# Reciprocal roots through logarithm and exponential, the group norm's variances inside a value product, and experts taken in pairs

### What does this kernel compute?

```
kk = heads(k * k_k)
kk = kk / jnp.maximum(jnp.sqrt(jnp.sum(kk * kk, axis=-1, keepdims=True)), 1e-12)
...
y = ((y - mean) * lax.rsqrt(var + R_GN_EPS)).reshape(b, s, R_WIDTH)
y = y * ln_w + ln_b
y = (y + bonus.reshape(b, s, R_WIDTH)) * g
...
# for every expert e, on the tokens that chose it
u = x_pad[tok] @ w1[e] + b1[e]                      # 1024 -> 2048
glu = jnp.minimum(u[:, :D_FF], SWIGLU_LIMIT)
lin = jnp.clip(u[:, D_FF:], -SWIGLU_LIMIT, SWIGLU_LIMIT)
act = glu * jax.nn.sigmoid(SWIGLU_ALPHA * glu) * (lin + 1.0)
y = act @ w2[e] + b2[e]                             # 1024 -> 1024
```

### What does the change do?

- The reciprocal root in the normalisation of k: ScalarE takes the logarithm and then exp(-0.5 x) of the clamped sum of squares, where before ScalarE took the square root and VectorE the reciprocal.
- The group norm's root is done in the same way. Its variance products run half way through the last value product (`av`, 2), and VectorE's part of the stage stands ahead of that product, with the gain, the shift, the bonus and the output gate folded beforehand.
- Experts go in pairs: both first products, then both second products, the transposes, gathers and scatters spread between them. The pieces are loaded in that order. The activation and its input have two buffers.
- The early buffers hold expert 0's second weights, and are filled once more with pieces 18 and 19 of the new order, the last two of expert 3's first product.

```diff
-         ("gn", 0), ("av", 2), ("gn2", 0), ("attn_s", 2), ("gates", (1, 0)), ("gates", (1, 1)), ("gates", (1, 2)),
+         ("gn", 0), ("gn2", 0), ("av", 2), ("attn_s", 2), ("gates", (1, 0)), ("gates", (1, 1)), ("gates", (1, 2)),
...
-AHEAD = 2
+AHEAD = {8: (0, 0), 9: (1, 0), 18: (0, 1), 19: (1, 1)}
...
+        def number(j, s):
+            return 2 * PIECES * (j // 2) + (4 * (j % 2) + s if s < 4 else 8 + 2 * (j % 2) + s - 4)
+        def numbered(m):
+            j, n = 2 * (m // (2 * PIECES)), m % (2 * PIECES)
+            return (j + n // 4, n % 4) if n < 8 else (j + (n - 8) // 2, 4 + n % 2)
         def place(g, j, s):
-            m = PIECES * j + s
-            return m if isinstance(g, int) and GROUP * PIECES * g + m < SLOTS else m - AHEAD
+            m = number(j, s)
+            return m - sum(1 for a in AHEAD if not isinstance(g, int) or g or a < m)
         def piece_slot(g, j, s):
@@ -335,13 +344,13 @@
         def is_ahead(g, j, s):
-            return isinstance(g, int) and 0 <= PIECES * (GROUP * g + j) + s - SLOTS < AHEAD
+            return isinstance(g, int) and g == 0 and number(j, s) in AHEAD
...
-            def token_quarters(kind, idx, q0):
+            def token_quarters(kind, idx, q0, halfway=None):
...
                     else:
                         quarter_done[q] = (Filled(kind), ledger[(kind, (*idx, NT - 1))][1])
+                    if q == q0 + 1 and halfway:
+                        halfway()
...
+            def variances():
                 pe.wait_ge(S("gnsq_ready"), 1)
                 for half in range(2):
                     done(mm(claim("gv", half)[:, :], cc("jblk"), gnq[:, half * W:(half + 1) * W], start=True, stop=True), "gv")
             def az(kind, g):
-                token_quarters(kind, (g,), FIRST_QUARTER[(kind, g)])
+                token_quarters(kind, (g,), FIRST_QUARTER[(kind, g)], variances if (kind, g) == ("av", NG - 1) else None)
...
-            def expert(r, g, j):
-                k = n = r * E + GROUP * g + j
-                gq = r * QUADS + g
-                reached(pe, "act_ready", k)
+            def first_product(r, g, j):
+                k, gq = r * E + GROUP * g + j, r * QUADS + g
+                reached(pe, "expert_step", 4 * k - 2)
                 for s in range(4):
                     if s % 2 == 0:
                         pe.wait_ge(S("xg_evac"), r * HALVES + GROUP * g + j // 2 * 2 + 1 + s // 2)
@@ -912,28 +923,53 @@
                             if kc == KC - 1 and i == 0:
                                 ins.then_inc(S("u0_filled"), 1)
                     piece_used(ins, gq, j, s)
-                scatter(n, 0)
+            def turn_both(k):
                 for i in range(2):
                     pe.wait_ge(S("u_evac"), 2 * k + 1 + i)
                     turn_u(i)
+            def turn_gates(k):
                 pe.wait_ge(S("Gw_ready"), k + 1)
-                pe.wait_ge(S("gt_evac"), n + 1)
-                gather(r, g, j)
+                pe.wait_ge(S("gt_evac"), k + 1)
                 for t in range(NT):
                     ins = nc.tensor.transpose(GB[:, t * P:(t + 1) * P], Gw[:, t, :], ident)
                 ins.then_inc(S("gt_filled"), 1)
-                scatter(n, 1)
+            def second_product(gq, j, s, runs):
+                w = piece(pe, gq, j, 4 + s)
+                for c in runs:
+                    for half, hs in enumerate((LO, HI)):
+                        ins = mm(YB[hs, :], actT[j % 2][:, (2 * c + s) * CAP:(2 * c + s + 1) * CAP],
+                                 w[:, c * D + half * W:c * D + (half + 1) * W],
+                                 start=(s + c == 0), stop=(s + c == 4))
+                if runs[-1] == 3:
+                    piece_used(ins, gq, j, 4 + s)
+            def two_experts(r, g, j):
+                k, gq = r * E + GROUP * g + j, r * QUADS + g
+                first_product(r, g, j)
+                scatter(k, 0)
+                turn_both(k)
+                gather(r, g, j)
+                turn_gates(k)
+                scatter(k, 1)
+                first_product(r, g, j + 1)
                 pe.wait_ge(S("act_ready"), k + 1)
-                for s in range(2):
-                    w = piece(pe, gq, j, 4 + s)
-                    for c in range(4):
-                        for half, hs in enumerate((LO, HI)):
-                            ins = mm(YB[hs, :], actT[:, (2 * c + s) * CAP:(2 * c + s + 1) * CAP],
-                                     w[:, c * D + half * W:c * D + (half + 1) * W],
-                                     start=(s + c == 0), stop=(s + c == 4))
-                    piece_used(ins, gq, j, 4 + s)
+                second_product(gq, j, 0, range(4))
+                turn_both(k + 1)
+                second_product(gq, j, 1, range(4))
+                gather(r, g, j + 1)
+                pe.wait_ge(S("act_ready"), k + 2)
+                pe.wait_ge(S("y_evac"), k + 2)
+                second_product(gq, j + 1, 0, range(2))
+                scatter(k + 1, 0)
+                second_product(gq, j + 1, 0, range(2, 4))
+                scatter(k + 1, 1)
+                turn_gates(k + 1)
+                second_product(gq, j + 1, 1, range(4))
...
             def kkn(_):
+                for half in range(2):
+                    ps = filled(dve, "kn", half)
+                    drain(ts(tmp7[:, half * W:(half + 1) * W], ps[:, :], 1e-24, None, ALU.max), "kn")
                 drained(dve, "la", PAIRS - 1)
                 for p in range(PAIRS):
                     ins = v.tensor_tensor_scan(ch(cum)[:, p, :], cc("reset"), ch(sgw)[:, p, :], 0.0, ALU.mult, ALU.add)
                 ins.then_inc(S("cum_ready"), 1)
                 for half in range(2):
-                    drained(dve, "kn", half)
                     s = slice(half * W, (half + 1) * W)
-                    link(ts(tmp7[:, s], tmp7[:, s], 1e-12, None, ALU.max))
-                    link(v.reciprocal(tmp7[:, s], tmp7[:, s]))
-                    link(tt(kk[:, s], kk[:, s], tmp7[:, s], ALU.mult))
+                    dve.wait_ge(S("roots_ready"), 3 + half)
+                    ins = tt(kk[:, s], kk[:, s], tmp7[:, s], ALU.mult)
+                link(ins)
                 for p in range(PAIRS):
                     ins = ts(ch(tmp7)[:, p, :], ch(a_)[:, p, :], vcol("r_k_a", p), omka[:, p:p + 1], ALU.mult, ALU.add)
                 link(ins)
@@ -1253,20 +1291,18 @@
                 tt(gnq, gnd, gnd, ALU.mult).then_inc(S("gnsq_ready"), 1)
             def gn2(_):
-                for half in range(2):
-                    ps = filled(dve, "gv", half)
-                    s = slice(half * W, (half + 1) * W)
-                    drain(ts(gnr[:, s], ps[:, :], 1.0 / RD, GN_EPS, ALU.mult, ALU.add), "gv")
-                dve.wait_ge(S("gn_root"), 1)
-                link(v.reciprocal(gnr, gnr))
+                low_parts(FIRST_QUARTER[("av", NG - 1)] + QUARTERS)
+                for p in range(PAIRS):
+                    stt(ch(bv)[:, p, :], ch(bv)[:, p, :], vcol("r_ln_b", p), ch(g_)[:, p, :], ALU.add, ALU.mult)
+                for p in range(PAIRS):
+                    ins = ts(ch(g_)[:, p, :], ch(g_)[:, p, :], vcol("r_ln_w", p), None, ALU.mult)
+                link(ins)
+                link(tt(gnd, gnd, g_, ALU.mult))
+                dve.wait_ge(S("roots_ready"), 8)
                 link(tt(gnd, gnd, gnr, ALU.mult))
-                for p in range(PAIRS):
-                    ins = ts(ch(gnd)[:, p, :], ch(gnd)[:, p, :], vcol("r_ln_w", p), vcol("r_ln_b", p), ALU.mult, ALU.add)
-                link(ins)
-                link(tt(gnd, gnd, bv, ALU.add))
                 dve.wait_ge(S("pj_filled"), ledger[("pj", (2, KC - 1))][1])
-                tt(yT[:, :, :].rearrange("p a b -> p (a b)"), gnd, g_, ALU.mult).then_inc(S("yb_ready"), 1)
+                tt(yT[:, :, :].rearrange("p a b -> p (a b)"), gnd, bv, ALU.add).then_inc(S("yb_ready"), 1)
...
-                add_back(n, 0)
+                if j % 2 == 0:
+                    add_back(n, 0)
...
+                lin_, act_ = lin[j % 2], actT[j % 2]
                 dve.wait_ge(S("tu_filled"), 2 * k + 1)
+                if j % 2 == 0:
+                    products(dve, gq, j - 1, 5) if j else products(dve, gq - 1, GROUP - 1, 5)
                 own(biased(glu, TU, 0), 1)
                 ts(glu, glu, LIMIT, None, ALU.min).then_inc(S("glu_ready"), 1)
                 dve.wait_ge(S("tu_filled"), 2 * k + 2)
-                own(biased(lin, U0, 1), 2)
-                own(ts(lin, lin, LIMIT, -LIMIT, ALU.min, ALU.max), 3)
-                own(stt(lin, lin, 1.0, glu, ALU.add, ALU.mult), 4)
+                own(biased(lin_, U0, 1), 2)
+                own(ts(lin_, lin_, LIMIT, -LIMIT, ALU.min, ALU.max), 3)
+                own(stt(lin_, lin_, 1.0, glu, ALU.add, ALU.mult), 4)
                 dve.wait_ge(S("sig_ready"), k + 1)
-                products(dve, gq, j - 1, 5) if j else products(dve, gq - 1, GROUP - 1, 5)
```

(98 more changed lines are left out.)

### What does the profiler show before the change?

One profiled execution on the slowest core, in us unless ns is written; L12 is line 12 of the kernel. 1 busy time (PEld: TensorE's weight loads), 2 busy tenths in 40 slices (PEclk: granted clock), 3 DMA queues, 4 the chain that ended last, 5 costly groups with the idle time before them and its releaser, 6 DMA issues.

```text
span 1418.6 us, 20322 instructions
## 1 busy us (share of the span) xinstructions
PE 1299.2 (92%) x8281; PEld 712.4 (50%) x8281; DVE 497.0 (35%) x899; ACT 291.8 (21%) x604; POOL 69.7 (5%) x114
## 2 busy tenths in 40 slices
PE   6998998989899999999999989888998889989897
PEld 5847987877798533333433333333333333333332
DVE  5575444555743332312412332123221232212322
ACT  5534335433531111101100100001000110001100
POOL 0011123213000000000000000000000000000000
PEclk9999999999999999999999999999999999999999
DMA  9323342313277998999999999999999999999996
GB/s 292 120 95 115 120 142 98 120 61 120 80 276 246 396 367 342 429 427 427 428 428 429 429 428 429 428 429 428 429 428 428 429 428 429 429 429 429 429 429 263
DMA packets 70084, 464.74 MB, mean 328 GB/s; under 512 B 6254, under 2 KB 26440, under 8 KB 45320
## 3 DMA queue, kind: packets, MB, share of 16 engines
q1 hardware_dynamic: 69508, 459.61, 79.4%
q10 hardware_dynamic: 516, 4.28, 0.7%
HBM read 462.83 MB, written 1.05 MB: 327 GB/s over the span
## 4 chain that ended last, share of the span: by engine, by line
PE 58%; DMA 28%; DVE 10%; issue 2%; ACT 1%; POOL 1%; SPq 0%; DVEq 0%; ACTq 0%; POOLq 0%
PE bank L910 18%; DMA ring<-in_exp_w 15%; DMA PY<-in_exp_w 12%; PE bank L933 10%; PE bank L590 4%; PE bank L778 3%; PE bank L490 3%; PE bank L491 3%; PE bank L492 3%; PE bank L505 2%; PE bank L507 2%; PE bank L506 2%; PE bank L788 2%; PE bank L880 2%; DVE x L1375 1%
## 5 line engine op out<-in xcount | busy, mean ns | idle before, releaser
L910 PE MATMUL bank<-ring,merged 128*64 128x512 f32 x1536 | 341.6, 594 | 32.3 <-DMA ring<-in_exp_w 32.3
L1375 DVE TENSOR_TENSOR x<-x,bank 128x512 f32<-128x512 f32 x128 | 82.0, 682 | 662.3 <-PE bank L880 662.3
L910 PEld LDWEIGHTS bank<-ring,merged 128*64 128x64 f32 x1536 | 110.1, 137 | 258.0 <-issue 210.6
L933 PE MATMUL bank<-ring,gains 128*64 128x512 f32 x768 | 170.1, 595 | 23.4 <-DVE gains L1413 23.4
L1466 ACT ACTIVATE A<-bank 128x512 f32<-128x512 f32 x90 | 52.4, 598 | 468.4 <-PE bank L910 446.0
L986 DVE TENSOR_TENSOR w_lo<-ring,w_hi 128x1024 fp32r<-128x1024 f32 x78 | 97.1, 1253 | 92.3 <-ACT w_hi L1466 92.2
L933 PEld LDWEIGHTS bank<-ring,gains 128*64 128x64 f32 x768 | 53.6, 137 | 138.6 <-issue 108.6
L1466 ACT ACTIVATE w_hi<-ring 128x1024 fp32r<-128x1024 f32 x78 | 82.0, 1061 | 107.7 <-PE bank L507 67.6
L490 PE MATMUL bank<-h_hi,w_hi 128*128 128x256 f32 x304 | 91.0, 299 | 1.1 <-DVE h_lo L1056 1.1
L1466 ACT ACTIVATE const<-bank 128x512 f32<-128x512 f32 (+1 forms) x65 | 31.7, 488 | 291.8 <-PE bank L933 244.3
L491 PE MATMUL bank<-h_lo,w_hi 128*128 128x256 f32 x304 | 86.7, 285 | 0.0
(11 more groups left out here) (265 smaller groups left out, 1364.8 us busy)
## 6 DMA issues: line engine op xcount, KB each, us to landing
ring<-in_exp_w SPq DMA_DIRECT2D x144, 2048.0 KB, 31.8
PY<-in_exp_w SPq DMA_DIRECT2D x23, 2048.0 KB, 31.9
A<-in_exp_w SPq DMA_DIRECT2D x23, 2048.0 KB, 30.4
ring<-in_w_in SPq DMA_DIRECT2D x39, 1024.0 KB, 5.1
ring<-in_w_branch SPq DMA_DIRECT2D x6, 1024.0 KB, 5.5
ring<-in_w_mem_kv SPq DMA_DIRECT2D x4, 1024.0 KB, 5.1
EA<-in_exp_w ACTq DMA_DIRECT2D x2, 2048.0 KB, 12.3
A<-in_w_out SPq DMA_DIRECT2D x1, 2048.0 KB, 8.0
```

Source lines behind the costliest of these rows:

```text
L910: ins = mm(bank[hs, :], xgT[:, j // 2, kc, j % 2 * CAP:(j % 2 + 1) * CAP], w[:, row * 2 * D + c * W:row * 2 * D + (c + 1) * W], start=(kc ...
L933: ins = mm(YB[hs, :], actT[:, (2 * c + s) * CAP:(2 * c + s + 1) * CAP], w[:, c * D + half * W:c * D + (half + 1) * W], start=(s + c == 0), ...
L1375: tt(x[:, t, s], x[:, t, s], (C0, C1)[half][:, :], ALU.add).then_inc(S("c_added"), 1)
```

### How fast was the old version?

| | |
|---|---|
| median of 3 runs | 1423.89 us (1422.93 to 1424.31) |
| the profiled execution | 1420.44 us, span 1418.6 us |
| busy share of the span | PE 92%, PEld 50%, DVE 35%, ACT 21%, POOL 5% |
| DMA | 464.74 MB, mean 328 GB/s |
| chain that ended last | PE 58%, DMA 28%, DVE 10% |

### Faster or slower?

Change in run time: -1.1%.

The changed kernel takes 1409.13 us (median of 4 runs, 1407.13 to 1410.29) against 1423.86 us: a ratio of 0.9891, with a 95% interval of 0.9878 to 0.9904. It is 14.7 us faster, and 1409.5 us was forecast. The profiled execution took 1407.13 us, with a span of 1405.3 us, 13.3 us less than the span before. PE is busy for 93% of the span (92% before), and the DMA moves a mean of 331 GB/s (328).

The account below looks back on a forecast made before the run. The experts' weight stream at the full DMA rate, 428 GB/s, was taken to set the end: its start, holes and what follows its last piece. 6 + 6.5 + 2 = 14.5 us, from 1423.9 to 1409.5 us, likely 1401 to 1418.

Parts of the forecast that it names:

- Ahead of the stream: Before the experts' weights: TensorE's waits of 0.7, 3.6 and 2.6 us nearly go, less 1 us left over: 6 us earlier.
- The root of k: First reciprocal, under a cross-attention product: TensorE waits only 0.71 us for what follows it, so little is won.
- The hole: Weights' stream, 520 to 600 us, at 386 GB/s not 428: refilling the early buffers returns some 6.5 of 7.9 us.
- Later the pairing brings nothing: Experts after 600 us: the weights' stream is already full, so running experts in pairs gains no time there.
- The outcome that was feared: Expert pairs: TensorE holds slots too long, making gaps in every pair; one microsecond per expert gives 1441.5 us; slower: 0.05.
- The tail: After the last weight piece: only the last half product and a few scatters follow, about 12.5 us, not 14.6: 2 us less.

### Why was the prediction right, and where its steps were off?

The main cause, outright: from about 450 us to near the end this kernel moves 403 MB of weights, nearly all of that time at 428 GB/s, and the change starts that stream earlier, takes a hole out of it and shortens what follows its end. From the first issue of an expert's piece to the end of the trace it is 963.7 us before and 954.5 us after, 9.2 us less, and the first issue itself comes 4.1 us earlier. Added one after the other the parts make up the whole: the roots and the group norm's place alone bring the kernel from 1424.15 to 1417.4 us (6.7 us), the experts in pairs with their early buffers filled once bring it to 1414.34 us (3.1 us), and the second fill of the two early buffers brings it to 1409.13 us (5.2 us; this last was timed beside 1423.86 us of the kernel before). Each of these kernels has an interval of some 1.7 us each way, so the single steps are known to 2 or 3 us only. The order in pairs was timed only as such a difference.

The forecast of 14.5 us was met within 0.3 us by luck, as its errors cancel. The traces give 4.9 us of waits where 6 were forecast, 7.9 us of hole where 6.5 were, and 1.4 us of tail where 2 were.

- *Ahead of the stream, 6 us forecast.* Right in place. The part alone gave 6.7 us, and the time from the first issue of an expert's piece to the end stayed at 963.8 us against 963.7. But the waits account for 4.9 us of that and not for 6. Of the waits for an eviction and for the branch product, 3.61 and 2.55 us, which were to go but for 1 us, 1.96 us stayed: ScalarE makes the six evictions of the value product and the transposes in a row, 3.00 us from 365.92 on, and TensorE's next transposes wait for the last of them. The remaining 2 us or so go with the clock: the runs of this part alone had a mean granted clock of 0.992 or 0.993, those of the kernel before beside them a median of 0.990, and the kernel before itself was 1.6 and 2.4 us under its median in its two runs at 0.993 and 0.994. Whether the change keeps the clock higher, or this was chance, stays open. The forecast also left open whether the new place or the new form of the root would do it. With the square root and the 6.55 us reciprocal put back in the new place the kernel took 1410.33 us, within the noise of 1409.13: the place does it, and a slow instruction under a product that lasts longer costs little.

- *The root of k, 0.7 us forecast.* VectorE's two reciprocals of 3.35 us went, and with them TensorE's wait of 0.71 us; a cross-attention product of 13.9 us had covered the rest, as forecast. In the new form ScalarE loads a function table for the logarithm and another for the exponential, at 69.35 and at 71.94 us, 1.28 us each. The Trainium skill, in ScalarE: Activation LUTs, section "Table sets: the hidden batching unit", says that a logarithm followed by an exponential needs one load, since one set has both; the measurement decides, and in both places of this kernel there were two loads. They are no more than before: the old form loads one table ahead of the square root, at 70.16 us, and one ahead of the next exponential, at 86.27 us, where the kernel after needs none, and both kernels have 12 loads in all. At k's root the second load ran while VectorE did its scans; the exponentials behind it held VectorE for 0.29 us.

- *The hole, 6.5 us forecast.* Right, but put down to one thing where there are two. The rate between 520 and 600 us went from 386 to 428 GB/s, worth 7.9 us. Taking the second fill out of the changed kernel costs 5.2 us, and putting it alone into the kernel before gives 5.0 us, so it works without the pairs. The order in pairs does the rest: with the early buffers filled once the hole is 4.6 us long and not 6.3, as the queue's pause between two pieces is 14.8 us and not 16.5. A second hole was overlooked and stays. Between 480 and 500 us the changed kernel moves 279 GB/s, (428 - 279) / 428 x 20 = 7.0 us, since its queue issues nothing from 483.3 to 496.9 us, until the first expert's first product has freed a slot; the kernel before loses as much there (341 GB/s from 480 to 500 us, 369 from 500 to 520 us: 6.8 us). No kernel here tried to close it.

- *Later the pairing brings nothing, as forecast.* TensorE is quicker in pairs, 52.6 us for two experts against 53.7 to 54 before it catches up with the weights at about 780 us, and the stream moves 428 GB/s in both kernels. The outcome that was feared, in which the pairs would hold slots and make holes, did not come: in the changed kernel no stretch of 20 us between 500 and 1380 us is below 426 GB/s. The Trainium skill, in DMA: Bandwidth & Descriptors, section "Specifications", gives 435 GB/s as the ceiling of the fabric; by that the stream has 1.6% left, an estimate, and the 428 GB/s of this case's traces agree with it.

- *The tail, 2 us forecast.* The size was nearly right, 1.4 us, and the reason was wrong. The step that failed is that only the last half product and a few scatters would have to follow the last piece, 12.5 us in all. The stream ended near 1390.6 us and the span 14.7 us later. In the kernel before it ended near 1402.2 us, by its DMA share, and not at the 1404 us of the forecast, so there 16.4 us followed it and not 14.6. The last landing that TensorE waited for was the third from the end, at 1382.52 us, and behind it stand 15.4 us of TensorE work (3.65 and 2.05, then 1.94, 1.13, 1.94, 1.13, 0.44 and 3.65 us, which overlap a little), while the two pieces still to come need 9.8 us. A tail is bounded by each of the last pieces and the work behind it, not by the last piece alone. From the start of the third product from the end, 24.2 us were left before and 22.8 after. The other traces agree: 24.1 us (1414.7 - 1390.63) in the old order of experts with the part ahead of the stream alone, and 22.8 us (1409.8 - 1387.02) in pairs with the early buffers filled once.

### What carries over to other kernels?

Where a stream of weights at full rate sets the end, look for three things only: when it starts, where its queue issues nothing for longer than the data in flight lasts, and how much work stands behind each of its last pieces. A buffer that is filled once is worth a second look: filling it again cost one condition on the queue and gave 5 us. And before a slow instruction is replaced by a quicker form, see whether it can be placed under a longer product: the 6.55 us reciprocal showed as a wait of 1.44 us once it stood there, and as nothing clear of the noise in the timed runs.

### What did the runs show of the hardware that was not expected?

The granted clock falls in the mixers' part at places that change from one execution to the next, with nearly the same work in the stretch. Windows of 330 to 340 us, first of the kernel before and then of the kernel before with the second fill added, whose mixers' part is the same:

```profile
330.00:340.00 10.00, 7.27 (x143) 6.50 (x138) 5.32 (x14) 2.24 (x10) 5.11 (x11) 1.00 0.16 54
```

```profile
330.00:340.00 10.00, 7.26 (x126) 6.49 (x126) 4.24 (x11) 3.97 (x18) 5.30 (x12) 0.84 0.33 107
```

TensorE is busy for 7.27 and 7.26 us; the mean granted clock is 1.00 in one and 0.84 in the other, a part of the stretch at the lower level of 1.2 GHz. In windows of 10 us the clock of the first is below 1.00 from 240 to 260 and from 360 to 390 us, that of the second from 120 to 130, 240 to 260, 300 to 320, 330 to 350 and 370 to 380 us. From 60 us to the first issue of an expert's piece TensorE is busy for 369.91 us in the first and for 374.56 us in the second; 1.7 us of these 4.7 come back in shorter waits (25.0 and 23.3 us idle), and the first issues stand at 454.88 and 457.81 us. Single traces thus differ by some 3 us with no cause in the kernel, which is why the parts above are taken from medians, and from distances behind the first issue. Medians of a few runs carry some of it too, as the clocks of 0.990 and 0.992 above show.
